# Four-quadrant matrix inversion in a two-block transformer kernel, with level masks from GpSimd

## The chip, the cores and the metric

The kernel runs on one core of one Trainium2 chip. The metric is the device time of one execution in microseconds (us). Engines are named as in the profile: PE is the TensorE matmul stream, PEld its weight loads, DVE is VectorE, ACT is ScalarE, POOL is GpSimd, SP is SyncE. L1252 is line 1252 of the kernel.

## The reference

Two transformer blocks over 512 tokens of width 1024, all in float32. The first block mixes by retention (8 heads) and by an RWKV-7 recurrence (8 heads of 64), then cross-attends to a memory and ends with an MLP; the second block has other attention mixers and a gated FFN. What matters here is the recurrence of the RWKV mixer:

```python
def step(state, inp):
    r_t, w_t, k_t, v_t, a_t, b_t = inp
    sa = jnp.einsum('bhvk,bhk->bhv', state, a_t)
    state = (state * w_t[:, :, None, :] + sa[..., None] * b_t[:, :, None, :]
             + v_t[..., None] * k_t[:, :, None, :])
    return state, jnp.einsum('bhvk,bhk->bhv', state, r_t)
```

The kernel doesn't step through 512 tokens. It cuts them into 8 chunks of 64; within a chunk the removal term `sa` couples the tokens by a strictly triangular 64x64 matrix, and what is needed is the inverse of (identity minus that matrix), for each of 8 chunks and 8 heads.

## The kernel before

The program is one instruction stream for each engine, written out by hand with semaphores. The stages follow each other: products of the first projection with the retention mixer and the RWKV preparation (`front1_*`), the inversion (`invert_*`), the chunk Grams (`grams_*`), the chunk scan (`scan_*`), the output projection, and the rest. Between inversion, Grams and scan there is a `stage_end`, at which PE, DVE and ACT wait for each other.

**How heads lie on the array.** Two heads make a pair; there are four pairs (`u` = 0 to 3). The even head lies on SBUF partitions 0 to 63, the odd one on 64 to 127. `chunk_products(bank, lhsT, rhs, u)` issues 16 matmuls of 64x64 by 64x64 in float32, eight chunks `c` times two halves `e`. Half e reads its 64 partitions `b` and writes the same 64 partitions of PSUM bank `bank`, so the half takes one corner (quadrant) of the 128x128 array: rows 0 to 63 with columns 0 to 63, and rows 64 to 127 with columns 64 to 127. The other two quadrants do nothing. Each float32 matmul shows in the trace as two MATMUL and two LDWEIGHTS records, so one call of `chunk_products` is 32 records; it is called a set below.

**The inversion.** `invert_pe` makes eight Gram sets: for each pair one in each orientation, banks u and 4+u. ACT keeps the first in `MT` (L1288). DVE makes from the two banks the level-0 inverse and its transpose, `XT` and `XM` (a mask multiply and an identity add each, L1299 to L1306), and multiplies `MT` by the mask of level 1 into `ML` (L1308). Then five levels double the block size. A level has, for each pair:

- one set Y = ML·XM into bank u (waits for `inv_masked`), kept by ACT in `YM` (L1293);
- one set for XT into bank u, and in levels 1 to 4 one set for XM into bank 4+u (waits for `inv_y_kept`);
- on DVE the two sums, L1315 and L1317, and then the mask multiply for the next level, L1319, which alone signals `inv_masked` to PE.

`ML` is a single buffer, so a level's mask multiply comes after the products of the level before. Masks are 64 columns wide and read over eight chunks with a stride of zero (`over_chunks`). POOL has no part in this stage: after `before_pool` (L1059) its next work is a norm much later.

**The scan** (`scan_pe`, L1416) goes through the eight chunks with 64x64 matmuls of the same two-quadrant layout, each step reading `XT`.

## Time and profile before

| | |
|---|---|
| median of 3 runs | 1714.04 us (1712.49 to 1716.74) |
| the profiled execution: its time, its span | 1717.84 us, 1716.0 us |
| PE, PEld, DVE, ACT, POOL busy | 1636.9, 1311.0, 902.6, 660.9, 77.4 us |
| mean granted clock of the core | 0.978 |
| inversion: first Gram to the first matmul of the next stage | 248.38 to 317.56 us |
| of it, the part from 265.48 to 316.76 | 51.28 us, on the chain as PE alone |

The span runs from the first to the last instruction of the profiled execution; its time is 1.84 us more. Times of day in the text are microseconds from the span's start. A matmul record is drawn with its pipeline's tail (218 ns for a 64x64 one), so the distance from the start of one record to the next is the cost, not the record's length.

### The profile page before, as it was taken

To read this page: it belongs to the slowest core of one execution; us is meant where nothing else is said; L and a number is where in the kernel's file an instruction comes from. 1 tells how busy PE (TensorE), PEld (TensorE's weight loads), DVE (VectorE), ACT (ScalarE), POOL (GpSimd) and SP (SyncE) were. 2 spreads that over 40 slices of the span, in tenths; PEclk is the share of its full clock that TensorE was granted. 3 is DMA by queue.
4 is the path that set the end of the run, shared out by engine and by line. 5 is a ranking of instruction groups with operands and counts; after the bars stand their busy time and mean duration, and the time that the engine had idled before them with its cause. 6 is when DMAs were issued, how large, how long until landed. Compare 5 with 4: busy or idle time off the path is not lost.

```text
span 1716.0 us, 25987 instructions
## 1 busy us (share of the span) xinstructions
PE 1636.9 (95%) x11207; PEld 1311.0 (76%) x11207; DVE 902.6 (53%) x1404; ACT 660.9 (39%) x990; POOL 77.4 (5%) x105
## 2 busy tenths in 40 slices
PE   7989998999998999999999999998899999999998
PEld 5856778977796778888888778676457788888887
DVE  6354587515444355555455644435864755555544
ACT  3215741234434254333241335455774422222220
POOL 1200100000000000000000200003300000000000
PEclk9989999999999999999999999997979999999999
DMA  6611220005342344536363441320002233333322
GB/s 211 172 49 50 74 86 3 4 27 171 100 148 73 109 142 148 196 114 209 119 220 110 136 131 56 99 74 26 1 14 85 62 102 94 92 104 88 99 86 86
DMA packets 150692, 170.29 MB, mean 99 GB/s; under 512 B 14296, under 2 KB 111202, under 8 KB 150194
## 3 DMA queue, kind: packets, MB, share of 16 engines
q1 hardware_dynamic: 142424, 156.82, 29.1%
q10 hardware_dynamic: 8154, 11.81, 2.4%
q8 instruction: 88, 1.44, 0.4%
q14 instruction: 26, 0.21, 0.0%
HBM read 164.12 MB, written 6.33 MB: 99 GB/s over the span
## 4 chain that ended last, share of the span: by engine, by line
PE 83%; DVE 6%; ACT 6%; DMA 2%; issue 1%; POOL 1%; ACTq 1%; SPq 0%; POOLq 0%; DVEq 0%
PE ps L389 64%; PE ps L1252 5%; PE ps L1416 2%; DMA sb_arena<-sb_arena 1%; PE ps L2377 1%; PE ps L2389 1%; DVE weights_low L412 1%; PE ps L2400 1%; PE ps L2565 1%; PE ps L1642 1%; ACT weights_high L409 1%; ACT sb_hT L2480 1%; PE ps L895 1%; PE ps L907 1%; PE ps L381 1%
## 5 line engine op out<-in xcount | busy, mean ns | idle before, releaser
L389 PE MATMUL ps<-left_high,weights_high 128*128 128x512 f32 (+1 forms) x1016 | 403.7, 397 | 8.6 <-DVE left_low L683 3.6
L412 DVE TENSOR_TENSOR weights_low<-sb_weights_raw,weights_high 128x2048 fp32r<-128x2048 f32 (+1 forms) x118 | 265.3, 2248 | 255.5 <-ACT weights_high L409 255.5
L389 PE MATMUL ps<-left_low,weights_high 128*128 128x512 f32 (+1 forms) x1016 | 396.3, 390 | 0.0
L389 PE MATMUL ps<-left_high,weights_low 128*128 128x512 f32 (+1 forms) x1016 | 396.2, 390 | 0.0
L409 ACT CAST weights_high<-sb_weights_raw 128x2048 fp32r<-128x2048 f32 (+1 forms) x118 | 221.4, 1876 | 340.8 <-PE ps L389 293.9
L389 PEld LDWEIGHTS ps<-left_high,weights_high 128*128 128x128 f32 (+1 forms) x1016 | 190.4, 187 | 62.4 <-issue 13.3
L389 PEld LDWEIGHTS ps<-left_high,weights_low 128*128 128x128 f32 (+1 forms) x1016 | 190.5, 187 | 41.3
L389 PEld LDWEIGHTS ps<-left_low,weights_high 128*128 128x128 f32 (+1 forms) x1016 | 190.6, 188 | 40.4 <-issue 1.7
L389 PE MATMUL ps<-weights_high,hidden_high 128*128 128x512 f32 x432 | 169.0, 391 | 0.0
L389 PE MATMUL ps<-weights_high,hidden_low 128*128 128x512 f32 x432 | 168.2, 389 | 0.0
L389 PE MATMUL ps<-weights_low,hidden_high 128*128 128x512 f32 x432 | 168.1, 389 | 0.0
L389 PE MATMUL ps<-weights_high,left_high 128*128 128x256 f32 (+2 forms) x320 | 107.7, 337 | 6.6 <-DVE sb_arena L475 4.3
L389 PE MATMUL ps<-weights_low,left_high 128*128 128x256 f32 (+2 forms) x320 | 106.1, 332 | 0.0
L389 PE MATMUL ps<-weights_high,left_low 128*128 128x256 f32 (+2 forms) x320 | 106.0, 331 | 0.0
L389 PEld LDWEIGHTS ps<-weights_high,hidden_low 128*128 128x128 f32 x432 | 81.1, 188 | 17.2
L389 PEld LDWEIGHTS ps<-weights_low,hidden_high 128*128 128x128 f32 x432 | 81.1, 188 | 16.7
L389 PEld LDWEIGHTS ps<-weights_high,hidden_high 128*128 128x128 f32 x432 | 81.1, 188 | 16.5
L1856 DVE TENSOR_TENSOR hidden_low<-sb_arena,hidden_high 128x512 fp32r<-128x512 f32 x54 | 37.4, 692 | 89.3 <-ACT hidden_high L1851 89.3
L389 PEld LDWEIGHTS ps<-weights_high,left_high 128*128 128x128 f32 x320 | 63.1, 197 | 15.1 <-DVE sb_arena L475 4.7
L1252 PE MATMUL ps<-sb_arena 64*64 64x64 f32 x2048 | 64.3, 222 | 6.1 <-DVE sb_arena L1308 5.3
L1252 PEld LDWEIGHTS ps<-sb_arena 64*64 64x64 f32 x2048 | 63.0, 139 | 6.7 <-DVE sb_arena L1308 5.8
L389 PEld LDWEIGHTS ps<-weights_low,left_high 128*128 128x128 f32 x320 | 63.3, 198 | 5.4 <-issue 0.5
(394 smaller groups left out, 2124.1 us busy)
## 6 DMA issues: line engine op xcount, KB each, us to landing
sb_weights_raw<-in_w_in SPq DMA_DIRECT2D x25, 1024.0 KB, 5.3
sb_yT<-in_ada_w SPq DMA_DIRECT2D x24, 1024.0 KB, 5.2
sb_weights_raw<-in_ffn_w_up SPq DMA_DIRECT2D x44, 512.0 KB, 4.7
sb_weights_raw<-in_mlp_w_up SPq DMA_DIRECT2D x16, 1024.0 KB, 6.2
sb_weights_raw<-in_mlp_w_down SPq DMA_DIRECT2D x16, 1024.0 KB, 7.6
sb_weights_raw<-in_ffn_w_down SPq DMA_DIRECT2D x10, 1024.0 KB, 5.0
sb_weights_raw<-in_xattn_w_kv SPq DMA_DIRECT2D x8, 1024.0 KB, 5.1
sb_weights_raw<-in_w_out SPq DMA_DIRECT2D x6, 1024.0 KB, 5.0
```

Of the source, the lines that this page charges most:

```text
L381: last = nc.tensor.matmul(o[:, i:i + 1], lhsT, rhs, start=True, stop=True)
L389: last = nc.tensor.matmul(o, lhsT, rhs, start=b["first"] and i == 0, stop=b["last"] and i == len(pairs) - 1)
L409: nc.scalar.copy(h[:, 0:n], raw[:, 0:n]).then_inc(w_high, 1)
L412: nc.vector.tensor_tensor(l[:, 0:n], raw[:, 0:n], h[:, 0:n].bitcast(F32), ALU.subtract).then_inc(w_low, 1)
L895: nc.tensor.matmul(ps[:, 2 + n % 4, 0:w], KTt[b, p_, kt * P:(kt + 1) * P], QT[b, p_, kt * P:S], start=True, stop=True).then_inc(ret_scores, 1)
L907: last = nc.tensor.matmul(ps[64 * e:64 * e + 64, 6 + p_ % 2, kt * P:S], VR[:, kt, h * 64:(h + 1) * 64], SCO[:, (s - 2) % 3, e, 0:w], start ...
L1252: last = nc.tensor.matmul(ps[b, bank, c * 64:(c + 1) * 64], lhsT(b, u, c), rhs(b, u, c), start=True, stop=True)
L1416: last = nc.tensor.matmul(o_of(b), *own_pairs[i], start=i == 0, stop=i == len(own_pairs) - 1)
L1642: last = nc.tensor.matmul(ps[b, 6 + o % 2, q0:S], v_of(x), PT[0:m, buf, x, q0:S], start=grp["begins"] and x == 0, stop=grp["ends"] and x = ...
L1856: nc.vector.tensor_tensor(HIDL[part % 2][:, i, :], x, HIDH[part % 2][:, i, :].bitcast(F32), ALU.subtract).then_inc(ff_low, 1)
L2377: nc.tensor.matmul(ps[:, j % 4, 0:it["w"]], l, r, start=True, stop=True).then_inc(mx_scores, 1)
L2389: last = nc.tensor.transpose(ps[0:m, 4 + e, i * P:(i + 1) * P], src[:, c0:c0 + m], ident)
```

## The change

Each head pair now may use all four quadrants.

- `chunk_products` has an option `crossed`: half e reads its own 64 partitions and writes the *other* 64 of PSUM, that is, it takes the quadrant of its rows and the other half's columns. With `beside`, a second product is issued in the same loop over chunks: after the two straight matmuls of a chunk come the two crossed ones of the second product, into another bank.
- The first Gram set is crossed, so that `XT` and `YM` hold the two heads of a pair on exchanged partitions; `XM` and `MT` lie as before. `MT` needs the straight orientation, so PE makes the first Gram again, straight, in four more sets.
- In a level, Y is a crossed set into bank 4+u. The sets for XT and XM are issued beside each other: 32 matmuls that alternate two straight, two crossed. Level 5 has only the straight set.
- The mask multiplies leave DVE. A new `masks_pool` makes all 20 on POOL, into two buffers in turn: `MASKED[0]` where `ML` was, `MASKED[1]` in the idle `hT`. From level 3 on a multiply waits for the Y set of two levels before (`inv_y`), which read the same buffer.
- DVE sums `XM` first and signals it alone (`inv_ready`), then sums `XT` (`inv_xt_kept`). PE waits for `inv_masked` and `inv_ready` before a Y set, and for `inv_y_kept` and `inv_xt_kept` before the pair of sets.
- In the scan the right-hand side and U are written to the other half's partitions, which undoes the exchange in `XT`. The number of instructions there is the same.

```diff
--- before.py
+++ after.py
@@ -1234,9 +1234,11 @@
         def pairs_view(o):
             return arena[:, o:o + 2048].rearrange("p (u c t) -> p u c t", u=4, c=NC)
-        MT, XM, ML, YM, XT = (pairs_view(o) for o in (0, 2048, 4096, 6144, 15872))
-        inv_gram, inv_kept, inv_masked, inv_y, inv_y_kept, inv_xt, inv_x = (sem("inv_" + n) for n in (
-            "gram", "kept", "masked", "y", "y_kept", "xt_sum", "x_sum"))
+        MT, XM, YM, XT = (pairs_view(o) for o in (0, 2048, 6144, 15872))
+        MASKED = [pairs_view(4096), hT[:, 0:4, :].rearrange("p u (c t) -> p u c t", c=NC)]
+        inv_ready = sem("inv_ready")
+        inv_gram, inv_kept, inv_masked, inv_y, inv_y_kept, inv_xt_kept, inv_x = (sem("inv_" + n) for n in (
+            "gram", "kept", "masked", "y", "y_kept", "xt_kept", "x_sum"))
         def bank_pair(n):
             return ps[:, n, :].rearrange("p (c t) -> p c t", c=NC)
@@ -1244,13 +1246,20 @@
         def over_chunks(mask):
             return cst(mask).rearrange("p (o t) -> p o t", o=1).to_broadcast([P, NC, 64])
-        def chunk_products(bank, lhsT, rhs, u):
+        def chunk_products(bank, lhsT, rhs, u, crossed=False, beside=None):
             for c in range(NC):
                 for e in range(2):
                     b = slice(64 * e, 64 * e + 64)
-                    last = nc.tensor.matmul(ps[b, bank, c * 64:(c + 1) * 64], lhsT(b, u, c), rhs(b, u, c),
+                    to = slice(64 - 64 * e, 128 - 64 * e) if crossed else b
+                    last = nc.tensor.matmul(ps[to, bank, c * 64:(c + 1) * 64], lhsT(b, u, c), rhs(b, u, c),
                                             start=True, stop=True)
+                if beside:
+                    bank2, lhsT2, rhs2 = beside
+                    for e in range(2):
+                        b, to = slice(64 * e, 64 * e + 64), slice(64 - 64 * e, 128 - 64 * e)
+                        last = nc.tensor.matmul(ps[to, bank2, c * 64:(c + 1) * 64], lhsT2(b, u, c), rhs2(b, u, c),
+                                                start=True, stop=True)
             return last
         def of_cols(t):
@@ -1265,59 +1274,67 @@
             for u in range(NPAIR):
                 pe.wait_ge(removal_ready, (u + 1, u + 1, 8, 8)[u])
+                chunk_products(u, of_cols(BT), of_cols(AT), u, crossed=True).then_inc(inv_gram, 1)
+                chunk_products(4 + u, of_cols(AT), of_cols(BT), u).then_inc(inv_gram, 1)
+            for u in range(NPAIR):
+                pe.wait_ge(inv_xt_kept, pe.count(inv_xt_kept))
                 chunk_products(u, of_cols(BT), of_cols(AT), u).then_inc(inv_gram, 1)
-                chunk_products(4 + u, of_cols(AT), of_cols(BT), u).then_inc(inv_gram, 1)
             for lv in range(1, 6):
                 for u in range(NPAIR):
                     pe.wait_ge(inv_masked, pe.count(inv_masked))
-                    chunk_products(u, of_pairs(ML), of_pairs(XM), u).then_inc(inv_y, 1)
+                    pe.wait_ge(inv_ready, pe.count(inv_ready))
+                    chunk_products(4 + u, of_pairs(MASKED[lv % 2]), of_pairs(XM), u, crossed=True).then_inc(inv_y, 1)
                 for u in range(NPAIR):
                     pe.wait_ge(inv_y_kept, pe.count(inv_y_kept))
-                    chunk_products(u, of_pairs(YM), of_pairs(XT), u).then_inc(inv_xt, 1)
-                    if lv < 5:
-                        chunk_products(4 + u, of_pairs(XT), of_pairs(YM), u).then_inc(inv_x, 1)
+                    if lv > 1:
+                        pe.wait_ge(inv_xt_kept, pe.count(inv_xt_kept))
+                    chunk_products(u, of_pairs(YM), of_pairs(XT), u,
+                                   beside=(4 + u, of_pairs(XT), of_pairs(YM)) if lv < 5 else None).then_inc(inv_x, 1)
         def invert_act(a):
             a.wait_ge(acc_done, w_in[-1]["blocks"][-1]["acc"])
             a.eng.dma_start(GUP0, A["rwkv_g_up"][0, 0:P]).then_inc(front_loaded, 16)
             a.eng.dma_start(GUP1[0:32], A["rwkv_g_up"][0, P:P + 32]).then_inc(front_loaded, 16)
+            a.skip(inv_gram, 2 * NPAIR)
             for u in range(NPAIR):
                 a.wait_ge(inv_gram, a.count(inv_gram))
                 nc.scalar.copy(MT[:, u], bank_pair(u)).then_inc(inv_kept, 1)
-                a.skip(inv_gram)
             for lv in range(1, 6):
                 for u in range(NPAIR):
                     a.wait_ge(inv_y, a.count(inv_y))
-                    nc.scalar.copy(YM[:, u], bank_pair(u)).then_inc(inv_y_kept, 1)
+                    nc.scalar.copy(YM[:, u], bank_pair(4 + u)).then_inc(inv_y_kept, 1)
+
+        def masks_pool(g):
+
+            for lv in range(1, 6):
+                for u in range(NPAIR):
+                    if lv == 1:
+                        g.wait_ge(inv_kept, u + 1)
+                    if lv >= 3:
+                        g.wait_ge(inv_y, NPAIR * (lv - 3) + u + 1)
+                    nc.gpsimd.tensor_tensor(MASKED[lv % 2][:, u], MT[:, u], over_chunks(f"lev{lv}_st"),
+                                            ALU.mult).then_inc(inv_masked, 1)
         def invert_dve(v):
             for u in range(NPAIR):
                 v.wait_ge(inv_gram, v.count(inv_gram))
-                v.wait_ge(inv_kept, v.count(inv_kept))
-                nc.vector.tensor_tensor(XT[:, u], bank_pair(u), over_chunks("lev0_st"), ALU.mult).then_inc(dve_order, 1)
-                v.wait_ge(dve_order, v.count(dve_order))
+                nc.vector.tensor_tensor(XT[:, u], bank_pair(u), over_chunks("lev0_st"), ALU.mult).then_inc(inv_xt_kept, 1)
+                v.wait_ge(inv_xt_kept, v.count(inv_xt_kept))
                 nc.vector.tensor_tensor(XT[:, u], XT[:, u], over_chunks("eye64"), ALU.add).then_inc(dve_order, 1)
                 v.wait_ge(dve_order, v.count(dve_order))
                 v.wait_ge(inv_gram, v.count(inv_gram))
                 nc.vector.tensor_tensor(XM[:, u], bank_pair(4 + u), over_chunks("lev0_ts"), ALU.mult).then_inc(dve_order, 1)
                 v.wait_ge(dve_order, v.count(dve_order))
-                nc.vector.tensor_tensor(XM[:, u], XM[:, u], over_chunks("eye64"), ALU.add).then_inc(dve_order, 1)
-                v.wait_ge(dve_order, v.count(dve_order))
-                nc.vector.tensor_tensor(ML[:, u], MT[:, u], over_chunks("lev1_st"), ALU.mult).then_inc(inv_masked, 1)
+                nc.vector.tensor_tensor(XM[:, u], XM[:, u], over_chunks("eye64"), ALU.add).then_inc(inv_ready, 1)
+            v.skip(inv_gram, NPAIR)
             for lv in range(1, 6):
                 for u in range(NPAIR):
-                    v.wait_ge(inv_xt, v.count(inv_xt))
+                    v.wait_ge(inv_x, v.count(inv_x))
                     if lv < 5:
-
-                        v.wait_ge(inv_x, v.count(inv_x))
-                    nc.vector.tensor_tensor(XT[:, u], XT[:, u], bank_pair(u), ALU.add)
-                    if lv < 5:
-                        nc.vector.tensor_tensor(XM[:, u], XM[:, u], bank_pair(4 + u), ALU.add).then_inc(dve_order, 1)
-                        v.wait_ge(dve_order, v.count(dve_order))
-                        nc.vector.tensor_tensor(ML[:, u], MT[:, u], over_chunks(f"lev{lv + 1}_st"),
-                                                ALU.mult).then_inc(inv_masked, 1)
+                        nc.vector.tensor_tensor(XM[:, u], XM[:, u], bank_pair(4 + u), ALU.add).then_inc(inv_ready, 1)
+                    nc.vector.tensor_tensor(XT[:, u], XT[:, u], bank_pair(u), ALU.add).then_inc(inv_xt_kept, 1)
@@ -1408,6 +1425,8 @@
             nc.scalar.copy(GW[:, f, :], ps[:, 5 + f % 2, :]).then_inc(gate_kept, 1)
         def scan_pe(pe):
+            other = {0: HALVES[1], 64: HALVES[0]}
+
             def mm(o_of, pairs_of):
                 pairs = [pairs_of(b) for b in HALVES]
@@ -1428,7 +1447,7 @@
                 if c:
                     pe.wait_ge(sc_s_ready, pe.count(sc_s_ready))
                 for u in range(NPAIR):
-                    last = mm(lambda b: ps[b, 0, 64 * u:64 * u + 64], lambda b: [
+                    last = mm(lambda b: ps[other[b.start], 0, 64 * u:64 * u + 64], lambda b: [
                         *([(AT[b, u, c * C:(c + 1) * C], STATE[b, c % 2, u, :])] if c else []),
                         (NTm[b, u, c, :], VTOK[b, u, c, :])])
                 last.then_inc(sc_rhs, 1)
@@ -1439,7 +1458,7 @@
                     outputs(c - 1, (0, 1))
                 pe.wait_ge(sc_rhs_kept, pe.count(sc_rhs_kept))
                 for u in range(NPAIR):
-                    last = mm(lambda b: ps[b, 1, 64 * u:64 * u + 64], lambda b: [(XT[b, u, c, :], RHS[b, u, :])])
+                    last = mm(lambda b: ps[other[b.start], 1, 64 * u:64 * u + 64], lambda b: [(XT[b, u, c, :], RHS[b, u, :])])
                 last.then_inc(sc_u, 1)
                 if c:
                     outputs(c - 1, (2, 3))
@@ -3117,6 +3136,7 @@
             rstd_pool(g, NORM_1)
             rotate_pool(g)
             before_pool(g)
+            masks_pool(g)
             rstd_pool(g, NORM_2)
             rstd_pool(g, NORM_3)
             rstd_pool(g, NORM_4)
```

On PE, around the last Y set of level 1 and the sets for XT and XM of pair 0 (`sb_arena` and `sb_hT` hold the operands, `ps` is PSUM). Before:

```order
L1252 MATMUL ps<-sb_arena 64x64 [waits inv_masked]
L1252 MATMUL ps<-sb_arena 64x64 x15
L1252 MATMUL ps<-sb_arena 64x64 [waits inv_masked]
L1252 MATMUL ps<-sb_arena 64x64 x15
L1252 MATMUL ps<-sb_arena 64x64 [waits inv_y_kept]
L1252 MATMUL ps<-sb_arena 64x64 x31
```

After:

```order
L1255 MATMUL ps<-sb_arena,sb_hT 64x64 [waits inv_ready,inv_masked]
L1255 MATMUL ps<-sb_arena,sb_hT 64x64 x15
L1255 MATMUL ps<-sb_arena,sb_hT 64x64 [waits inv_ready,inv_masked]
L1255 MATMUL ps<-sb_arena,sb_hT 64x64 x15
L1255 MATMUL ps<-sb_arena 64x64 [waits inv_y_kept]
L1255 MATMUL ps<-sb_arena 64x64
L1261 MATMUL ps<-sb_arena 64x64 x2
L1255 MATMUL ps<-sb_arena 64x64 x2
L1261 MATMUL ps<-sb_arena 64x64 x2
L1255 MATMUL ps<-sb_arena 64x64 x2
```

Before, a pair's 32 matmuls were 16 for one product and then 16 for the other, all on the same two quadrants; now two of the one (L1255) and two of the other (L1261) alternate, and the Y set has a second semaphore to wait for.

On DVE, the work of the last pair (3) at the start of the inversion and, right behind it, of pair 0 in level 1. Before:

```order
L1299 TENSOR_TENSOR sb_arena<-ps,sb_consts 128x512 [waits inv_kept,inv_gram]
L1301 TENSOR_TENSOR sb_arena<-sb_arena,sb_consts 128x512 [waits dve_order]
L1304 TENSOR_TENSOR sb_arena<-ps,sb_consts 128x512 [waits inv_gram,dve_order]
L1306 TENSOR_TENSOR sb_arena<-sb_arena,sb_consts 128x512 [waits dve_order]
L1308 TENSOR_TENSOR sb_arena<-sb_arena,sb_consts 128x512 [waits dve_order]
L1315 TENSOR_TENSOR sb_arena<-sb_arena,ps 128x512 [waits inv_x_sum,inv_xt_sum]
L1317 TENSOR_TENSOR sb_arena<-sb_arena,ps 128x512
L1319 TENSOR_TENSOR sb_arena<-sb_arena,sb_consts 128x512 [waits dve_order]
```

After:

```order
L1323 TENSOR_TENSOR sb_arena<-ps,sb_consts 128x512 [waits inv_gram]
L1325 TENSOR_TENSOR sb_arena<-sb_arena,sb_consts 128x512 [waits inv_xt_kept]
L1328 TENSOR_TENSOR sb_arena<-ps,sb_consts 128x512 [waits inv_gram,dve_order]
L1330 TENSOR_TENSOR sb_arena<-sb_arena,sb_consts 128x512 [waits dve_order]
L1336 TENSOR_TENSOR sb_arena<-sb_arena,ps 128x512 [waits inv_x_sum]
L1337 TENSOR_TENSOR sb_arena<-sb_arena,ps 128x512
```

A pair has four operations instead of five at the start, and two instead of three in a level. L1301, L1306, L1308 and L1319 before, L1325 and L1330 after, have two inputs in SBUF; the others read one input from PSUM.

On POOL, between `before_pool` and the next norm (L1317 is the new multiply), after the change:

```order
L1059 TENSOR_TENSOR sb_arena<-sb_arena 128x512 [waits rwkv_cum_ready] x4
L1317 TENSOR_TENSOR sb_hT<-sb_arena,sb_consts 128x512 [waits inv_kept] x4
L1317 TENSOR_TENSOR sb_arena<-sb_arena,sb_consts 128x512 x4
L1317 TENSOR_TENSOR sb_hT<-sb_arena,sb_consts 128x512 [waits inv_y] x4
L1317 TENSOR_TENSOR sb_arena<-sb_arena,sb_consts 128x512 [waits inv_y] x4
L1317 TENSOR_TENSOR sb_hT<-sb_arena,sb_consts 128x512 [waits inv_y] x4
```

The five rows of four multiplies are new; nothing stood between L1059 and L632 before.

## Rows read from the trace of the kernel before

**Rows 1.** The page's busy times, and its chain that ended last, by engine.

```profile
PE 1636.9 (95%) x11207; PEld 1311.0 (76%) x11207; DVE 902.6 (53%) x1404; ACT 660.9 (39%) x990; POOL 77.4 (5%) x105
...
PE 83%; DVE 6%; ACT 6%; DMA 2%; issue 1%; POOL 1%; ACTq 1%; SPq 0%; POOLq 0%; DVEq 0%
```

**Rows 2.** The chain that ended last, 240 to 400 us: start us, us, what.

```profile
248.38 7.89 PE ps L1252 x256
256.27 0.70 DVE sb_arena L1304
...
265.48 51.28 PE ps L1252 x1696
...
316.78 0.69 DVE sb_arena L1315
...
317.56 22.64 PE ps L1252 x768
```

**Rows 3.** Timeline of the Gram stage: start us, us, engine, line, operation [idle before].

```profile
248.92 2.46 DVE L1110 TENSOR_TENSOR sb_hT<-ps,sb_arena 128x512 f32<-128x512 f32 x4
...
251.32 0.69 DVE L1299 TENSOR_TENSOR sb_arena<-ps,sb_consts 128x512 f32<-128x512 f32 x1
...
252.04 0.69 DVE L1301 TENSOR_TENSOR sb_arena<-sb_arena,sb_consts 128x512 f32<-128x512 f32 x1
...
254.22 0.69 DVE L1308 TENSOR_TENSOR sb_arena<-sb_arena,sb_consts 128x512 f32<-128x512 f32 x1
...
254.83 0.68 DVE L1299 TENSOR_TENSOR sb_arena<-ps,sb_consts 128x512 f32<-128x512 f32 x1
...
258.46 1.15 PE L1252 MATMUL ps<-sb_arena 64*64 64x64 f32 x32 [1.27 <-DVE sb_arena L1308]
...
259.66 0.59 ACT L1293 COPY sb_arena<-ps 128x512 f32<-128x512 f32 x1 [1.84 <-PE ps L1252]
```

**Rows 4.** Timeline of level 3 on ACT and DVE.

```profile
287.85 0.59 ACT L1293 COPY sb_arena<-ps 128x512 f32<-128x512 f32 x1 [7.81 <-PE ps L1252]
...
288.78 0.59 ACT L1293 COPY sb_arena<-ps 128x512 f32<-128x512 f32 x1 [0.35 <-PE ps L1252]
...
292.59 0.69 DVE L1315 TENSOR_TENSOR sb_arena<-sb_arena,ps 128x512 f32<-128x512 f32 x1 [3.42 <-PE ps L1252]
293.19 0.68 DVE L1317 TENSOR_TENSOR sb_arena<-sb_arena,ps 128x512 f32<-128x512 f32 x1
293.91 0.69 DVE L1319 TENSOR_TENSOR sb_arena<-sb_arena,sb_consts 128x512 f32<-128x512 f32 x1
294.52 0.68 DVE L1315 TENSOR_TENSOR sb_arena<-sb_arena,ps 128x512 f32<-128x512 f32 x1
```

**Rows 5.** Windows: length, busy (x) of PE, PEld, DVE, ACT, POOL; granted clock, DMA share, GB/s.

```profile
265.40:269.00 3.60, 3.52 (x66) 3.52 (x68) 0.02 (x1) 0.59 (x1) 0.00 (x0) 0.50 0.00 0
269.00:273.00 4.00, 4.00 (x144) 4.00 (x141) 2.78 (x5) 0.00 (x0) 0.00 (x0) 1.00 0.02 4
```

**Rows 6.** Timeline of PE at 1108 us: loads of 64 columns, 31 streamed.

```profile
1108.19 3.93 PE L2124 MATMUL ps<-sb_yT 64*64 64x31 f32 x128
```

**Rows 7.** Timeline of PE at 1226 us: two heads on 128 rows by 64 columns each.

```profile
1226.44 1.09 PE L2400 MATMUL ps<-sb_hT,sb_arena 128*64 128x128 f32 x16
```

**Rows 8.** Timeline of PE at 429 us: transposes on the whole array.

```profile
429.50 0.93 PE L655 MATMUL ps<-sb_consts,sb_arena 128*128 128x128 f32 x7
```

**Rows 9.** Timeline at 44 us: POOL with DVE idle.

```profile
44.52 2.53 POOL L868 TENSOR_TENSOR sb_arena<-sb_arena 128x512 f32<-128x512 f32 x2 [28.91 <-ACT sb_arena L472]
```

**Rows 10.** Timeline at 87 us: POOL beside a DVE operation with two SBUF inputs.

```profile
87.38 1.68 POOL L868 TENSOR_TENSOR sb_arena<-sb_arena 128x512 f32<-128x512 f32 x1 [11.87 <-DVE sb_arena L858]
...
88.01 1.60 DVE L858 TENSOR_TENSOR sb_arena<-sb_arena 128x512 f32<-128x512 f32 x1
```

**Rows 11.** Timeline at 1208 us: POOL beside a DVE operation that reads PSUM.

```profile
1208.01 0.69 DVE L2432 CUSTOM_DVE_ANT_0 sb_hT<-ps,sb_arena 128x512 f32<-128x512 f32 x1 [0.40 <-PE ps L2377]
1208.15 0.46 POOL L2524 TENSOR_TENSOR sb_hT<-sb_hT,sb_arena 128x128 f32<-128x128 f32 x1
```

## The prediction

> **What bounds the kernel now.** I read the page first: PE is busy for 95% of the span and holds 83% of the chain that ended last, while POOL works 77.4 us in all [rows 1]. The question is then what PE does in the stage that the change touches. The chain in order of time answers it. From 248.38 PE makes the eight Gram sets. At 256.27 the chain goes over to DVE, which has four pairs' worth of mask multiplies and identity adds to do. At 265.48 PE takes it back and keeps it for 51.28 us and 1696 records without a break, until DVE's last sum at 316.78; the next stage begins at 317.56 [rows 2]. So the inversion has two parts: a start bound by DVE, and five levels bound by nothing but PE.
>
> A second look inside a level shows how tight this is. ACT copies of successive Y sets start 0.93 us apart, because that is how long one set of 32 records takes [rows 4]; that is 29.1 ns for each record. 1696 records are 53 sets: the last Y set of level 1, eight sets for XT and XM in level 1, three levels of twelve, and eight in level 5. 53 times 0.933 is 49.4 us, plus 0.2 us for the tail of the last matmul. The remaining 1.6 us is the clock: between 265.4 and 269.0 it was granted at half (1.2 GHz), after a DVE-bound stretch in which PE had stood mostly idle, and the 66 records of that window took 3.52 us, 53 ns each [rows 5]. DVE in a level is far from the bound: three operations per pair spaced at 0.60, 0.72 and 0.61 us [rows 4], 7.7 us of an 11.2 us level (12 sets).
>
> **What four quadrants are worth.** A record's cost at 64 columns is its quadrant's, not the engine's, if two things hold: tiles on different rows run at the same time, and tiles on the same rows but different columns do too. The first is in use now: at half clock the record cost nearly doubled (29 to 53 ns), so the array and not the issue of instructions sets the pace there [rows 5]. The second is new for this stage, but not for the kernel. At 1226 us two heads multiply on the same 128 rows and on different 64 columns each. 16 records of 128 columns lasted 1.09 us, the tail of the last included [rows 7]. On the whole array seven 128-column records lasted 0.93 us [rows 8]; with a last record of about 0.27 that is 0.66 over six gaps, 0.11 each. Sixteen one after another would need 15 x 0.11 + 0.27 = 1.9 us; eight pairs need 7 x 0.11 + 0.27 = 1.04. They ran as pairs. So column tiles overlap, row tiles overlap, and I take it that four quadrants do.
>
> For the beside loop, that means 64 records, 16 in each quadrant. If the quadrants are independent the pair of sets takes as long as one set, 0.933 us. If each further tile delays its round a little (I allow 3 to 4 ns for each of two more tiles in each of 16 rounds, about 0.1 us), it is 1.04. I take 0.95. Now it is 1.867. Only levels 1 to 4 have it, four pairs each, 16 times: 16 x (1.867 - 0.95) = **14.7 us**. Y sets and level 5 have one product and stay at 0.933.
>
> **What hangs on each wait in a level.** PE's new level is 4 x 0.933 + 4 x 0.95 = 7.5 us.
> DVE: two sums per pair at 0.60 us, 4.8 us, with the XM sum first, so Y of pair 0 could start 1.7 us into a stretch that PE fills until 3.8 us. Both sums read PSUM.
> ACT: four copies of 0.59 us; the pair of sets for u=0 comes three Y sets after its own Y. No wait.
> POOL: four multiplies. With DVE idle two of them took 2.53 us [rows 9], 1.27 each, so 5.1 us a level. Next to a DVE operation with two SBUF inputs, POOL took 1.68 and DVE 1.60 instead of 0.69 [rows 10]: they hold each other up. Next to a DVE operation that reads PSUM, DVE kept its 0.69 and POOL its 0.46 for 128 columns [rows 11]. In the levels DVE now has only operations of the second kind, so I use 1.3 us; were it 1.68, a level would need 6.7 us, still under 7.5. POOL is also a level ahead. Its wait for the Y set of two levels before is long over. I expect no PE wait in the levels, and count DVE's 20 removed multiplies at nothing: PE was the bound, they were hidden.
>
> **The start.** DVE starts its first pair at 251.32, after the four bonus products, and a pair of five operations costs 3.50 us (251.32 to 254.83) [rows 3]. Without the fifth it is 2.8, so DVE would be through pair 3's first multiply at 251.32 + 3 x 2.8 + 0.7 = 260.4. PE has its eight Gram sets out by 256, then four straight ones; that of pair 3 waits for this 260.4, and ends at 261.6 (1.15 with tail); ACT's copy 0.59 [rows 3], POOL's multiply 1.3: 263.5. PE itself, after the straight set, needs three Y sets: 264.1. So the last Y of level 1 starts at 264.1, against 265.48. But DVE's identity adds have two SBUF inputs, and POOL multiplies at the same time. Three adds fall into that stretch, and each can lose about 0.9 us (1.60 against 0.69 [rows 10]), which gives up to 2.7 us on DVE and, since the last multiply waits for the same chain, a start at 265.5 to 266. I take 265.0: **0.5 us** gained, and between +1.4 and -0.5. The four extra sets, 3.7 us of PE, are hidden by DVE's work here; without this cover they would cost 3.7 us.
>
> The half clock came after PE had stood idle between its Y sets. Now PE has four more sets in that stretch, so I expect the level part at full clock: **1.6 us** gained, or none.
>
> **Sum.** New end of the levels: 265.0 + 0.93 (last Y of level 1) + 16 x 0.95 + 16 x 0.933 (Y of levels 2 to 5) + 4 x 0.933 (level 5) + 0.2 = 300.0, against 316.76: 16.8 us less, which is 14.7 + 0.5 + 1.6. In the scan the crossed products are as many as before. Where a straight product follows a crossed one their ends can overlap, at most a few tens of ns at some 30 such places; I count 0, bound 1 us. What comes after the scan starts from `stage_end` and moves forward as a whole. The profiled execution took 1717.84 us, so it would become 1701.0; the median of the runs was 1714.04, 3.8 less, and 16.8 from it gives **1697.2 us**. Bounds of this case: 14.9 to 13.2 for the quadrants, 1.4 to -0.5 for the start, 1.6 or 0 for the clock, 1 or 0 for the scan: a gain between 12.7 and 18.9, with a us of run-to-run scatter 1694 to 1702.
>
> **The rivals.**
> *A common slot for each record.* A record of 64 columns costs 29.1 ns; but at 1108 us, where only 31 columns are streamed on the same two quadrants, 128 records also took 3.93 us with the tail, 29 ns each [rows 6]. That can be the weight load, which is 64 columns in both. It can also be that PE cannot start records faster than this. Then 64 records cost 1.87 us whatever the quadrants, and only the start and the clock are gained, 2.1 us: 1711.9. Against it: the doubling at half clock. Nowhere in the trace do four tiles run, so it isn't excluded. Something between, say half of the 14.7 us, is a case of its own: 7.3 + 2.1, 1704.6. The Trainium skill ("TensorE: Matmul & The Clock Gate", Part 1, on 56 ns against 53.3 ns) says that the start-to-start distance never falls below about 25 ns however small the matmul. By that rule, as an estimate, 64 records would take 1.6 us, the quadrants would give 16 x 0.27 = 4.3 us, and the time would be about 1707.6; the trace's 29.1 ns lie above that floor and don't test it.
> *Loads that can't hide.* This ends on the other side. If a weight load for one column half can't go on while the other half of the same rows is multiplying, each change of quadrant shows a load. A load of 64 columns costs at most one record's 58 ns in its quadrant (128 records on two quadrants in 3.7 us) [rows 6]. A beside round would go from 58 to about 113 ns per record in each row half, 4 records for each chunk: 8 x 4 x 0.113 = 3.6 us instead of 1.87, 16 times 1.75 = 28 us lost, less 2.1 gained: 1740. It decides for slower when the exposed part is over about 14 ns per record (512 such records, 7.2 us). Against it stand the pairs of rows 7, whose loads are hidden. The Trainium skill (the same page, Part 3, "The mechanism") speaks for it: a load overlaps a matmul in flight only when the row group differs. By it the sum would be 1740, and rows 7 say otherwise, since there both tiles cover all rows.
> *POOL or DVE becomes the bound.* If the two exclude each other even where DVE reads PSUM, a level costs 5.1 + 4.8 = 9.9 us instead of 7.5, four times 2.4 = 9.7 us given back: about 1707. Rows 11 speak against it. The same time comes if POOL is slow with the stride-zero mask, at 2.5 us a multiply, which no row shows.
>
> **How the numbers follow.** Full overlap 0.62; half of it 0.08; POOL or DVE as bound 0.05; the common slot 0.19; loads exposed 0.06. The predicted time is the first case's. A difference under 0.3%, 5.1 us, is what a measurement of this kernel can't tell from no change. The first three cases are faster by more (0.75), the common slot is inside it (0.19), the last is slower (0.06). Full overlap alone has its own range of 1694 to 1702; to leave out no more than 2 in 10 the range must reach to the common slot at 1712: 1693 to 1712.
>
> **What the profile after would show.** Right: the level period of ACT's first copies at about 7.5 us instead of 11.2; PE without a gap from about 265 to 300; a pair of sets in about 0.95 us; POOL multiplies at 1.3 us, ending well ahead of PE; a clock of 1.00 from 265 on. The common slot would show as Y copies at 0.93 us and levels still at 11.2; exposed loads as a pair of sets over 1.9 us; the port as DVE sums or POOL multiplies much longer than 0.69 and 1.3 us, and as PE waiting for `inv_masked` or `inv_ready`. I would be wrong above all if the rows on two tiles don't carry over to four.

## The result: 5.0 us less, where 16.8 were forecast

| | before | after |
|---|---|---|
| median | 1715.18 us (1711.86 to 1718.23, 20 runs) | 1710.20 us (1706.09 to 1717.51, 20 runs) |
| ratio | | 0.9977 (0.9966 to 0.9987) |
| profiled execution, span | 1716.0 us | 1710.6 us |
| first Gram to the next stage | 248.38 to 317.56: 69.18 us | 246.44 to 313.01: 66.57 us |

The interval of the ratio is 2 to 6 us of gain. The likeliest case had 1697.2 us and 1694 to 1702 as its own range, so the gain was over-forecast by a factor of more than three. The stated range, 1693 to 1712, holds the measured time only because it was stretched to reach the rival of a common slot. Busy times and chain of the profile page of after, beside [rows 1]:

```profile
PE 1620.4 (95%) x11335; PEld 1292.0 (76%) x11335; DVE 889.1 (52%) x1384; ACT 660.8 (39%) x990; POOL 104.3 (6%) x125
...
PE 81%; DVE 6%; ACT 6%; issue 2%; POOL 2%; DMA 2%; ACTq 1%; SPq 0%; DVEq 0%; POOLq 0%
```

PE is busy 16.5 us less, although it makes 128 records more. The size is that of the saving that was forecast. But the span only lost 5.4, and the share "issue" of the chain grew from 1 to 2%. The chain in order of time, the stage of [rows 2]:

```profile
246.44 4.74 PE ps L1255 x174
...
255.71 6.78 POOL sb_hT L1317 x4
...
277.15 1.62 issue
281.60 1.16 issue
...
288.35 1.62 issue
...
299.80 1.85 issue
...
312.22 0.69 DVE sb_arena L1337
...
313.01 22.64 PE ps L1255 x768
```

Before, the chain held one piece of 51.28 us with 1696 records without a break. Now it is broken again and again by "issue": time in which PE waited for nothing that the profile shows. The chain of waits between 250 and 320 us puts a sum on it (engine and line, what it waited for: total us, times, longest):

```profile
PE ps L1255 <- issue: 9.0, 8, 1.9
...
PE ps L1261 <- issue: 4.1, 4, 1.6
...
PEld ps L1255 <- POOL sb_hT L1317: 0.2, 1, 0.2
```

So 13.1 us of matmul idleness are named "issue", and 0.2 us a semaphore of POOL. None of the terms that I watched, POOL, DVE or ACT, holds PE up in the levels. How PE goes in between is shown by windows cut at the edges of its busy stretches (columns as in [rows 5]):

```profile
275.05:276.93 1.88, 1.88 (x127) 1.88 (x127) 1.38 (x3) 0.00 (x0) 1.88 (x2) 1.00 0.04 9
276.93:278.76 1.83, 0.22 (x16) 0.08 (x6) 1.10 (x2) 0.00 (x0) 0.31 (x1) 1.00 0.00 0
278.76:281.38 2.62, 2.62 (x125) 2.62 (x126) 2.12 (x4) 0.25 (x1) 0.20 (x1) 1.00 0.03 6
...
288.13:289.97 1.84, 0.22 (x15) 0.08 (x7) 1.15 (x2) 0.00 (x0) 0.00 (x0) 1.00 0.00 0
```

In the first row the four quadrants do exactly what was forecast: 127 matmul records and as many loads in 1.88 us, 14.8 ns a record, half of the 29.1 of before. The second row is where it goes: 1.83 us in which PE only lets the last matmuls run out (the records counted there are their tails), at full clock and with no wait that the profile shows. Then it runs again, through about 127 records, and stops again. 128 records in 1.88 + 1.83 = 3.71 us are 29 ns each, which is the old pace. A long wait has no record, so the timeline names it at the matmul that ends it:

```profile
278.76 0.27 PE L1255 MATMUL ps<-sb_arena 64*64 64x64 f32 x1 [1.62 <-issue]
```

ACT's copies of the first Y set of each level give the length of the levels, beside 287.85 in [rows 4] and its neighbours at 11.20 us:

```profile
269.90 0.58 ACT L1307 COPY sb_arena<-ps 128x512 f32<-128x512 f32 x1 [5.58 <-PE ps L1255]
...
281.13 0.59 ACT L1307 COPY sb_arena<-ps 128x512 f32<-128x512 f32 x1 [6.86 <-PE ps L1255]
...
292.38 0.58 ACT L1307 COPY sb_arena<-ps 128x512 f32<-128x512 f32 x1 [6.45 <-PE ps L1255]
...
304.14 0.58 ACT L1307 COPY sb_arena<-ps 128x512 f32<-128x512 f32 x1 [6.94 <-PE ps L1255]
```

Levels of 11.23, 11.25 and 11.76 us, not 7.5.

**What comes in blocks of 128 records.** 128 MATMUL and 128 LDWEIGHTS records are 256 instructions. The page lists a DMA queue that the kernel doesn't issue on:

```profile
q8 instruction: 90, 1.47, 0.4%
```

90 packets of 1.47 MB are 16.3 KB each. PE has 2 x 11335 = 22670 records in all, 252 for each packet; before it had 22414 over 88 packets, 255. In the experiments below 1280 PE instructions more brought 5 packets more (`extra_y`, 93 against 88), and 1792 fewer brought 7 fewer (`half_quads`, 83 against 90). So the queue is PE's, at 256 instructions a packet. The DMA view shows when the packets come. The first fence is after, 268 to 284 us: the row of GB/s has 40 slices of 0.4 us, and each number that isn't zero is one packet.

```profile
GB/s 0 41 0 0 0 0 0 0 0 0 0 41 0 0 0 0 0 0 0 0 41 0 0 0 0 0 0 0 0 41 0 0 0 0 0 0 0 0 0 41
...
q8 instruction: 5, 0.08, 2.3%
```

The same stretch of before:

```profile
GB/s 0 0 0 0 41 0 0 0 0 0 0 0 0 0 41 0 0 0 0 0 0 0 0 41 0 0 0 0 0 0 0 0 41 0 0 0 0 0 0 0
...
q8 instruction: 4, 0.07, 2.0%
```

Packets lie 9 or 10 slices apart in both, 3.6 to 4.0 us. Between 268 and 284 us after has packets in slices 1, 11, 20, 29 and 39, from about 268.6, and PE restarts at 271.22, 275.05, 278.76: 2.5 to 2.6 us behind a packet each time, and at 282.76 3.0 us behind the next one. My reading, theory A from here on: PE's instructions come in packets of 256, one for every 3.7 us or so, 14.6 ns an instruction. A level of before has 12 sets of 64 instructions, 768, that is three packets, 11.2 us. It had that length because the two quadrants of the array also take 58 ns for two matmul records with their two loads. The array's pace and that of the supply coincided, and a faster array finds no more instructions.

**Where the 5 us come from.** The last Y set of level 1 starts at 262.53, which is 16.1 us after the first Gram (17.1 before: -1.0). From there to DVE's last sum it takes 49.7 us instead of 51.3 (-1.6). That is what the window at half clock had cost before [rows 5], and after has no such window; but the kernel without the second Gram was at half clock until 268.5 and still took 49.6 us over this stretch (263.14 to 312.77), so the clock alone doesn't explain it (more behind `straight_pool`). The stage is 2.6 us shorter. The scan is 0.4 us shorter. Another 1.9 us of the profiled difference lie ahead of the first Gram, where the programs are the same; the first Gram of the twelve profiles taken in all starts anywhere between 244.1 and 249.1.

### The profile page after: what moved, and what is told of

Same layout as the page of the kernel before. It is cut to its first block, busy times and chain, and to the rows that moved or that the text cites. A ratio compares the mean times of both kernels' runs of the same rounds, so it can differ in the third digit from the quotient of the medians.

```text
span 1710.6 us, 26259 instructions
## 1 busy us (share of the span) xinstructions
PE 1620.4 (95%) x11335; PEld 1292.0 (76%) x11335; DVE 889.1 (52%) x1384; ACT 660.8 (39%) x990; POOL 104.3 (6%) x125
## 3 DMA queue, kind: packets, MB, share of 16 engines
q8 instruction: 90, 1.47, 0.4%
## 4 chain that ended last, share of the span: by engine, by line
PE 81%; DVE 6%; ACT 6%; issue 2%; POOL 2%; DMA 2%; ACTq 1%; SPq 0%; DVEq 0%; POOLq 0%
PE ps L389 64%; PE ps L1255 3%; PE ps L1435 2%; DVE weights_low L412 1%; DMA sb_arena<-sb_arena 1%; PE ps L2396 1%; PE ps L2408 1%; PE ps L1661 1%; PE ps L2584 1%; PE ps L2419 1%; ACT sb_hT L2499 1%; ACT weights_high L409 1%; PE ps L895 1%; PE ps L907 1%; ACT sb_arena L672 1%
## 5 line engine op out<-in xcount | busy, mean ns | idle before, releaser
L389 PEld LDWEIGHTS ps<-weights_high,hidden_low 128*128 128x128 f32 x432 | 81.1, 188 | 17.1
L389 PEld LDWEIGHTS ps<-weights_high,hidden_high 128*128 128x128 f32 x432 | 81.1, 188 | 16.6
L389 PEld LDWEIGHTS ps<-weights_high,left_low 128*128 128x128 f32 x320 | 62.3, 195 | 5.1
L2499 ACT ACTIVATE sb_hT<-sb_hT,sb_stat 128x512 f32<-128x512 f32 (+4 forms) x96 | 49.2, 514 | 41.1 <-DVE sb_stat L2451 41.0
```

The lines of the kernel that those rows point to most:

```text
L389: last = nc.tensor.matmul(o, lhsT, rhs, start=b["first"] and i == 0, stop=b["last"] and i == len(pairs) - 1)
L2499: nc.scalar.activation(s, s, ACT.Exp, scale=-1.0, bias=MINS[:, r:r + 1], accum_out=SUMS[:, r:r + 1]).then_inc(mx_exp, 1)
```

## The experiments

The first four ran beside a before of 1715.54 us (29 runs), the next four beside one of 1713.85 (19 runs). "Levels" are the distances between ACT's copies of the first Y set of a level.

**Two quadrants, all else as after.** The second product of the loop is written straight too; this changes what is computed. Is the quadrant itself worth anything?

```diff
                     for e in range(2):
-                        b, to = slice(64 * e, 64 * e + 64), slice(64 - 64 * e, 128 - 64 * e)
-                        last = nc.tensor.matmul(ps[to, bank2, c * 64:(c + 1) * 64], lhsT2(b, u, c), rhs2(b, u, c),
+                        b = slice(64 * e, 64 * e + 64)
+                        last = nc.tensor.matmul(ps[b, bank2, c * 64:(c + 1) * 64], lhsT2(b, u, c), rhs2(b, u, c),
```

> The changed kernel, but the second product of the pair writes its own half's partitions, so that all 64 records stay on two quadrants; number of instructions, waits and engines as in the changed kernel (the sums for XM are then of exchanged heads, so the output is not the reference's). Theory A (supply): PE gets its instructions in blocks of 256, one block per 3.7 to 3.8 us, and that sets the pace of the levels with two quadrants as with four. It expects the changed kernel's time within 1.5 us, near 1710, a level of 11.2 to 11.5 us, and PE without gaps. Theory B (hidden waits): the quadrants gain 14.7 us in the pairs of sets, and waits between PE, ACT, DVE and POOL in a level give most of it back. It expects a longer level, by up to 3.7 us each, and a time between 1715 and 1725.

Measured: 1714.53 us, ratio 0.9985 (0.9973 to 0.9998). This is 4.3 us above after, where theory A had allowed 1.5: its time missed, its picture of the levels roughly held. Levels 11.1, 12.0 and 11.6 us, idle "issue" of 1.9 us in sum instead of 13.1. The chain of it:

```profile
310.57 3.77 PE ps L1255 x124
...
317.97 22.64 PE ps L1255 x768
```

PE filled by itself the time in which it stood idle in after, and the levels stayed as long. So half the array was taken away and levels 2 to 5 hardly changed. The other 4 us between it and after lie ahead of that: it was at half clock from 258.9 to 265.8, and from the first Y copy of level 1 to that of level 2 it took 12.1 us (263.15 to 275.26) instead of 9.3.

**Without the second Gram.** After without the four straight sets; ACT keeps the crossed one in `MT`, so the masks are of the wrong head. Is the start bound by them?

```diff
-            for u in range(NPAIR):
-                pe.wait_ge(inv_xt_kept, pe.count(inv_xt_kept))
-                chunk_products(u, of_cols(BT), of_cols(AT), u).then_inc(inv_gram, 1)
```

> The changed kernel without the four straight Gram sets: the masked matrix is kept from the crossed Gram (so the two heads of a pair are exchanged in it, and the output is not the reference's). 64 matmuls, 256 PE instructions, are gone, just one block. Theory A (supply) expects up to 3.7 us less than the changed kernel, less what the start of the inversion waits for DVE anyway: 1 to 3.7 us. Theory B (hidden waits in the levels) expects the start to end when DVE is done, as before: 0 to 1 us less.

Measured: 1710.64 us, 0.9978 (0.9966 to 0.999). No gain over after; this expectation missed. The last Y set of level 1 starts at 263.14, since DVE and POOL set it, and PE, with more idleness, fell to half clock (windows, columns as above):

```profile
258.30:268.50 10.20, 7.33 (x208) 7.21 (x210) 5.84 (x8) 1.17 (x2) 9.52 (x7) 0.50 0.01 3
```

The four sets are thus hidden, as forecast. The later levels are 10.4 to 11.5 us. From the start of the last Y set of level 1 to DVE's last sum it takes 49.6 us, of which the first 5.4 are at half clock, against 49.7 at full clock in after: here half clock costs nothing that shows.

**A tiny matmul in an idle quadrant.** Before, with one more 64x1 by 64x1 matmul for each chunk of each set in the levels.

```diff
             for c in range(NC):
+                for e in range(tiny):
+                    b, o = slice(64 * e, 64 * e + 64), slice(64 - 64 * e, 65 - 64 * e)
+                    nc.tensor.matmul(ps[o, bank, c * 64:c * 64 + 1], lhsT(b, u, c)[:, 0:1], rhs(b, u, c)[:, 0:1],
+                                     start=True, stop=True)
```

> The kernel before the change, with one additional matmul of 64x1 by 64x1 for each chunk of every set of the levels, in a quadrant that stands idle, overwritten by the product that follows it. 57 sets get 8 each, 456 matmuls or 1824 PE instructions, with next to no array work. Theory A (supply) expects 1824 x 14.65 ns = 27 us more than before, 1740. If the array sets the pace of the kernel before, as the prediction had it, idle quadrants take the work for nothing: 0 to 4 us more.

Measured: 1888.38 us, 1.1011 (1.0993 to 1.103), 173 us more. Neither theory had this. The timeline of PE:

```profile
300.03 0.48 PE L1256 MATMUL ps<-sb_arena 64*64 64x64 f32 x4
300.44 0.19 PE L1252 MATMUL ps<-sb_arena 64*1 64x1 f32 x2
300.56 0.37 PE L1256 MATMUL ps<-sb_arena 64*64 64x64 f32 x2
```

The window from the first level to the last (columns as above):

```profile
257.60:493.20 235.60, 234.78 (x2716) 168.32 (x2718) 40.90 (x62) 11.12 (x19) 0.00 (x0) 0.50 0.01 1
```

A chunk takes 0.53 us instead of 0.117: the matmul of 64 by 1 starts only when those of 64 by 64 are about through, and the other way round, so a chunk has two changes. 448 chunks times 0.41 us are 184 us, close to what was lost. And all of it ran at half clock, which the stalled PE never left; there a chunk of before would cost 4 x 53 ns, 0.21 us. So 0.32 us a chunk go to the two changes of tile shape and the tiny matmul itself, at 1.2 GHz, and the rest is clock. The experiment tests something else than it was made for. The Trainium skill ("TensorEngine Tiling (Array Packing)", Key Properties) says that changing the tiling drains the array; this run agrees, and puts a price on it. Instruction packets came three in 24 us, so the supply follows the demand when PE is slow.

**All but the quadrants.** POOL's masks, `XM` signalled by itself, but both products straight and one after the other, no second Gram, the scan as in before.

```diff
-                    chunk_products(u, of_pairs(YM), of_pairs(XT), u,
-                                   beside=(4 + u, of_pairs(XT), of_pairs(YM)) if lv < 5 else None).then_inc(inv_x, 1)
+                    last = chunk_products(u, of_pairs(YM), of_pairs(XT), u)
+                    if lv < 5:
+                        last = chunk_products(4 + u, of_pairs(XT), of_pairs(YM), u)
+                    last.then_inc(inv_x, 1)
```

> The kernel before on its two quadrants, with only the other parts of the change: masks on POOL in two buffers a level ahead, XM summed first and signalled alone. No crossed product, no second Gram, the scan as before; 256 PE instructions fewer than the changed kernel. Theory A (supply) expects the whole gain of the change and perhaps a little more, as the levels cost the same and one block less is needed: 1708 to 1711. Theory B, in which the quadrants bring part of the gain, expects 1712 to 1715.

Measured: 1714.77 us, 0.9998 (0.9985 to 1.0011): no change, where 1708 to 1711 was expected. The chain:

```profile
263.04 52.29 PE ps L1255 x1696
...
316.15 22.64 PE ps L1255 x768
```

That is PE as in [rows 2], 1696 records without a break and levels of 11.20 us. Its start was at half clock from 258.6 to 268.8. Masks on POOL and the earlier signal are worth nothing by themselves: in the levels DVE wasn't what PE waited for.

**The gain needs the quadrants, but in level 1 only.** The two kernels that take the rest of the change and stay on two quadrants are at before's time (1714.53 and 1714.77); the two with four quadrants are 4 us below (1710.20 and 1710.64). The four together are clear of the noise, `two_quadrants` against after alone isn't. The profiles place the gain in level 1. ACT's first copy of level 2, in before and in this kernel:

```profile
276.65 0.59 ACT L1293 COPY sb_arena<-ps 128x512 f32<-128x512 f32 x1 [8.57 <-PE ps L1252]
```

```profile
275.22 0.59 ACT L1306 COPY sb_arena<-ps 128x512 f32<-128x512 f32 x1 [9.58 <-PE ps L1255]
```

From the start of the last Y set of level 1 to this copy it takes 11.2 us in before and 7.4 in after; with half clock until 268.8 it takes 12.2 here, and with half clock until 268.5, but on four quadrants, 8.3 in `no_second_gram`. From the copy to DVE's last sum it takes 40.1 us in before and here, 42.3 in after and 41.4 in `no_second_gram`. The quadrants gain about 4 us in level 1, behind a start in which PE waited for DVE, and lose 1 to 2 of them again where packets come a little slower than PE drew them in before. That level 1 lives on instructions which had come during the wait fits this, but isn't shown.

**Half the array's work, the same instructions.** As the last one, but in the levels each matmul loads and streams 32 columns instead of 64 (the products are incomplete, and DVE writes its sums aside). Array and supply part here: by the array a level gets much shorter, by the supply it doesn't.

```diff
+        def narrow_products(bank, lhsT, rhs, u):
+            for c in range(NC):
+                for e in range(2):
+                    b, to = slice(64 * e, 64 * e + 64), slice(64 * e, 64 * e + 32)
+                    last = nc.tensor.matmul(ps[to, bank, c * 64:c * 64 + 32], lhsT(b, u, c)[:, 0:32],
+                                            rhs(b, u, c)[:, 0:32], start=True, stop=True)
+            return last
```

> The two-quadrant kernel with masks on POOL (straight_pool), with every product of the levels cut to its first 32 columns of weights and its first 32 streamed columns, and the level sums written aside, so that the level-0 inverse is what the scan reads (the output is not the reference's). The number of PE instructions, the waits and the engines are as there; the array work of each record is about half. If the array sets the pace of a level (58 ns for a round of two records), a set takes about 0.5 us and a level about 6 us, DVE needing 4.8; the time falls by some 20 us, to 1694. Theory A (supply of PE's instructions, 256 per 3.7 to 3.8 us) expects a level of 11.2 us as before, with gaps in PE, and a time within 3 us of straight_pool's 1714.8.

Measured: 1710.55 us, 0.997 (0.9955 to 0.9985). The chain in a level:

```profile
275.70 2.21 PE ps L1271 x127
277.92 1.67 issue
279.59 2.21 PE ps L1271 x127
281.79 1.25 issue
```

The time is 4.2 us below straight_pool's 1714.77, where theory A had allowed 3. Only two quadrants work here, yet the picture is that of after: 127 records at 17.4 ns, a stop, 127 records, a stop, a period of 3.4 to 4.1 us, levels of 10.9 to 11.2 us. Four quadrants are thus not needed for the stop; it comes after 127 records either way. This is the run that decides between the theories: the array would have given 1694. Its 4 us fit what was said of level 1: from the last Y set of level 1 to ACT's first copy of level 2 it takes 9.2 us (264.93 to 274.08) instead of 12.2, with half the array's work.

**More instructions in idle quadrants.** Before, with the Y product made once more, crossed, between its own matmuls, into a bank that the next product overwrites. The array has room for it; the supply hasn't.

```diff
+                if doubled is not None:
+                    for e in range(2):
+                        b, to = slice(64 * e, 64 * e + 64), slice(64 - 64 * e, 128 - 64 * e)
+                        last = nc.tensor.matmul(ps[to, doubled, c * 64:(c + 1) * 64], lhsT(b, u, c), rhs(b, u, c),
+                                                start=True, stop=True)
```

> The kernel before the change, in which each of the 20 Y sets also makes its product a second time, crossed, in the two idle quadrants, into the bank that is overwritten next; results are as before. 320 matmuls more, all 64x64, 1280 PE instructions or five blocks. If the array sets the pace, idle quadrants take them for nothing: 0 to 2 us more than before. Theory A expects 1280 x 14.65 ns = 18.8 us more, less up to 3.7 for the four sets at the start, which waits for DVE: 1731 to 1735.

Measured: 1724.84 us, 1.0049 (1.003 to 1.0068), 11.0 us more between the medians. The first copies of levels 2 to 5:

```profile
276.35 0.59 ACT L1298 COPY sb_arena<-ps 128x512 f32<-128x512 f32 x1 [9.56 <-PE ps L1257]
...
290.32 0.59 ACT L1298 COPY sb_arena<-ps 128x512 f32<-128x512 f32 x1 [9.12 <-PE ps L1257]
...
305.23 0.59 ACT L1298 COPY sb_arena<-ps 128x512 f32<-128x512 f32 x1 [9.94 <-PE ps L1257]
...
319.05 0.59 ACT L1298 COPY sb_arena<-ps 128x512 f32<-128x512 f32 x1 [8.84 <-PE ps L1257]
```

Levels of 13.97, 14.91 and 13.82 us, where the array alone would have kept 11.2. A level has 1024 instructions instead of 768, four packets instead of three; at 3.7 us that makes 14.8, and the mean of 14.2 is 3.56 us a packet. The total is below the 1731 to 1735 that the supply was expected to give, and far above the 0 to 2 us of the array: both expectations missed, and the truth lies nearer the supply's. Perhaps the first level again starts from packets that came while PE waited for DVE; that isn't shown.

**Half the instructions.** If 256 instructions in 3.7 us are the limit, the way on is fewer instructions. A float32 matmul is two loads and two multiplies; a bf16 one is one of each. Here `XM`, `XT`, `YM` and the masks are held in bf16 for the levels (sums stay float32 in PSUM, the result of level 5 is float32): the inverse then has the precision of bf16 operands. Once with four quadrants:

```diff
-        MASKED = [pairs_view(4096), hT[:, 0:4, :].rearrange("p u (c t) -> p u c t", c=NC)]
+        XMR, YMR, XTR = (half_at(n, arena_base, o) for n, o in (
+            ("inv_xm_h", 4096), ("inv_ym_h", 6144), ("inv_xt_h", 5120)))
+        MASKED = [half_at("inv_mask_h0", arena_base, 7168), half_at("inv_mask_h1", hT_base, 0)]
...
-                    chunk_products(u, of_pairs(YM), of_pairs(XT), u,
-                                   beside=(4 + u, of_pairs(XT), of_pairs(YM)) if lv < 5 else None).then_inc(inv_x, 1)
+                    chunk_products(u, of_pairs(YMR), of_pairs(XTR), u,
+                                   beside=(4 + u, of_pairs(XTR), of_pairs(YMR)) if lv < 5 else None).then_inc(inv_x, 1)
```

> The changed kernel with the operands of the level products rounded to bfloat16 (XM, XT, YM and the masked matrix; sums still read PSUM in float32; the last XT is kept in float32 for the scan). A matmul is then one MATMUL and one LDWEIGHTS instead of two and two, so a level has 384 PE instructions instead of 768. Theory A expects a level of 384 x 14.65 ns = 5.6 us, and 24 us less than the changed kernel, about 1687. Theory B (hidden waits in the loop of the four engines cost 3 to 4 us in each level) expects a level of 7 us or more and at most 17 us less.

Measured: 1684.86 us, 0.9819 (0.9794 to 0.9844), 29 us less than before: the fastest version here. Its chain:

```profile
259.31 12.62 POOL inv_mask_h L1323 x10
...
286.81 25.10 PE ps L1261 x768
```

And once with two quadrants, the same bf16 operands in the kernel with all but the quadrants:

```diff
+                    last = chunk_products(u, of_pairs(YMR), of_pairs(XTR), u)
+                    if lv < 5:
+                        last = chunk_products(4 + u, of_pairs(XTR), of_pairs(YMR), u)
+                    last.then_inc(inv_x, 1)
```

> straight_pool (two quadrants, masks on POOL) with the same bfloat16 operands: again 384 PE instructions in a level, on two quadrants. Theory A expects the same level of 5.6 us as with four quadrants, and a time within 2 us of half_quads plus the difference of the two starts. A theory in which quadrants count expects half_quads to be faster by a level's array work, 1 us or more for each level.

Measured: 1687.92 us, 0.9834 (0.9811 to 0.9858). Its chain:

```profile
248.27 19.60 POOL inv_mask_h L1322 x13
...
288.75 24.19 PE ps L1261 x768
```

The stage takes 42.7 and 43.4 us instead of 69.2. Nearly all of it comes from the operands; the quadrants add at most 3 us. POOL with 1.3 to 1.4 us a mask and DVE with two sums a pair are now on the chain. The supply isn't out of it either: PE waits 4.3 us on "issue" with four quadrants and 2.3 with two. By DVE's first sums the levels are 5.2 to 6.0 us, about the 5.6 that theory A expected, but DVE's eight sums alone need 4.8. And one pass instead of two halves the array's work together with the instructions. So these two show that one-pass operands pay; that the supply was the limit rests on `narrow` and `extra_y`.

**The two kernels once more**, unchanged, for a second profile each.

> The kernel before once more, unchanged, for a second profile. Question: how much of the 4 to 5 us by which the changed kernel is faster comes from the inversion, and how much is scatter ahead of it. In the first profile of before the first Gram starts at 248.38, in that of after at 246.44, and in the profiles of six experiments between 244.1 and 248.2, though the code ahead of it is the same. Theory A (scatter): the first Gram starts between 244 and 249, the stage from there to the next one lasts 69.2 us as in the first profile, within 0.5, levels 11.2 us apart. Rival: half the clock's window is itself chance; then the stage lasts 67.6 (without the 1.6 us at half clock).

> The changed kernel once more, unchanged, for a second profile. Theory A (supply of PE's instructions sets the levels): the gaps of 1.8 us after each 128 records are there again, levels 11.2 to 11.8 us apart, the stage 66.6 us within 0.5 and no window at half clock in it. Rival: the gaps came from a disturbance of that one execution (other traffic on the DMA queues); then the levels lie nearer 7.5 us, and the stage nearer 53 us.

Measured, one execution each: 1715.24 and 1709.63 us. In the chain of before:

```profile
266.24 52.30 PE ps L1252 x1696
```

and in that of after:

```profile
266.87 1.87 issue
...
301.23 1.85 issue
```

The stops are there again, 14.0 us of them. The stages last 70.2 us (249.14 to 319.34, at half clock from 261.8 to 272.0) and 67.5 us (246.95 to 314.43, never at half clock). So the 2.6 us of the first pair of profiles is 2.7 in the second, with each stage half a microsecond longer than I had allowed, and the difference between them the same. Ahead of the stage both pairs differ by 2 us, with the same instructions; other kernels with the old or the new stage lie on either side, so I take it for scatter, but haven't shown it.

## Why the prediction was wrong

**The pair of sets at 0.95 us: wrong, and it is the step that failed.** It has two halves. That four quadrants of the array run at the same time was right: 127 records in 1.88 us. That PE could be fed at this rate was not examined. I multiplied a rate that exists for 128 records by 16 pairs of sets, and the 14.7 us came back as 13.1 us of "issue". Four levels of 7.5 us needed an instruction every 9.8 ns; the supply gives one every 14.6.

**The exclusion of a common limit: wrong.** "At half clock the record cost nearly doubled (29 to 53 ns), so the array and not the issue of instructions sets the pace there" holds at half clock only, and I carried it over to full clock. At full clock the two paces were equal, 29 ns of array for a record and 29 ns of supply for a record and its load. Half clock makes the array slower than the supply, and the doubling can't tell how close the second limit lies. The rival of a common slot came near, 1711.9 us against 1710.2 measured, but not by its mechanism, so the match is in part luck: there is no slot for each record, as 14.8 ns shows; there is a limit for 256 instructions. Its evidence was [rows 6], 29 ns with half the columns streamed. With loads of 32 columns as well, records came at 17.4 ns in a burst, so [rows 6] was the load's width, and pointed at the right rival for another reason.

**Loads exposed: rightly rejected.** In 1.88 us 127 loads lie beside 127 matmuls on four quadrants, two of which share rows. The Trainium skill's rule that only another row group lets a load overlap ("TensorE: Matmul & The Clock Gate", Part 3) doesn't hold for these tiles, nor does its floor of 25 ns from start to start (Part 1), by which I had estimated 1707.6: the starts here are 14.8 ns apart in the mean.

**POOL and DVE in the levels: right.** DVE's and POOL's means from 247 to 313 us (sums of XT, then of XM, then masks in `arena`):

```profile
L1337 DVE TENSOR_TENSOR sb_arena<-sb_arena,ps 128x512 f32<-128x512 f32 x20 | 13.6, 681 | 5.4 <-PE ps L1255 5.4
...
L1336 DVE TENSOR_TENSOR sb_arena<-sb_arena,ps 128x512 f32<-128x512 f32 x16 | 10.9, 684 | 23.6 <-PE ps L1261 23.6
L1317 POOL TENSOR_TENSOR sb_arena<-sb_arena,sb_consts 128x512 f32<-128x512 f32 x8 | 9.9, 1266 | 0.0
```

Sums of 0.68 us and masks of 1.27, the stride-zero mask among them: neither slows the other where DVE reads PSUM. At these prices a level of 7.5 us would have had room for them.

**The start: right within its bounds.** 1.0 us gained against 0.5, with +1.4 to -0.5 as bounds. As feared, POOL's first four masks took 6.78 us, 1.69 each, beside DVE's identity adds, which rose from 0.69 to 0.92 and 1.04. They ended 16.0 us after the first Gram, where I had worked out 15.1; for just this risk I had put the last Y set of level 1 at 16.6, and it came at 16.1.

**The clock: right in level, its cause and worth not shown.** The granted clock is 1.00 from the first Gram to the end of the levels. Kernels without the four extra sets fell to half (1.2 GHz) for about ten microseconds (`no_second_gram`, `straight_pool`), but `two_quadrants`, which has them, fell too, from 258.9 to 265.8. So the sets alone don't keep the clock up. Nor is it shown that full clock gave the 1.6 us: from the last Y set of level 1 on, `no_second_gram` took 49.6 us, half clock included, against 49.7 in after.

**The scan and the rest: right**, 40.4 against 40.8 us, counted at 0 with a bound of 1.

**The chances.** I gave the common slot 0.19 against 0.62. What should have raised it stood in the trace of before: four packets of instructions in 16 us, evenly spaced, at the pace of PE. By itself that row shows no limit, since packets also follow a slower PE (11 us apart in `tiny_extra`).

## What to carry over

Before promising that PE will go faster on small matmuls, count its instructions: a float32 matmul is four, and with 64 by 64 tiles this kernel already took them about as fast as they came, 256 in some 3.7 us. A limit that is equal to another doesn't show by halving the first one's speed; look for the second in its own view, here the DMA queue of instructions, and ask what pace it would have if the first were gone. Where PE stops for "issue" after each 128 pairs of load and multiply, what helped here was fewer instructions (one-pass operands), far more than a better layout of the array.

## What the runs showed of the hardware

- PE's instructions come in 16 KB packets of 256, in this stage 3.4 to 4.1 us apart when PE asks for more, whether it takes a record in 14.8 ns or in 17.4 (3.56 us in the mean in `extra_y`, 3.7 in `narrow`, 3.8 in after). The Trainium skill ("Runtime: NRT & Kernel Launch", Instruction fetch mechanics) has the same blocks of 256 and calls the cost of crossing one mostly hidden; in these runs it stays hidden in before, where PE takes 3.7 us over a block, and 1.2 to 1.9 us are exposed where it takes 1.9 to 2.2. What sets the 3.7 us, the packet's way or how many are asked for at a time, is open. So is how many blocks can be waiting: the first level of after, behind a start in which PE waited, took 9.29 us (copies at 260.61 and 269.90) instead of 11.2, which may be the sign of a store.
- Four 64 by 64 quadrants run at the same time, loads included: 14.8 ns a record in float32.
- A change between tiles of 64 and of 1 column costs at most about 0.16 us at half clock (0.32 us for the two of a chunk, the tiny matmul included), against nothing between quadrants of one shape; and a stage full of them stayed at half clock for 235 us although PE counts as busy.
- POOL and DVE slow each other with two SBUF inputs each (masks 1.69 instead of 1.27 us, adds 1.04 instead of 0.69), and not where DVE has one input in PSUM.
